# A hybrid diffusion block with a mixture of experts: h made in rows, a one-hot gather for the first item and a one-hot scatter for the last

## The chip, the cores and the metric

The kernel runs on one core of a Trainium2 chip. The metric is device time in microseconds (us) for one launch. The engines are TensorE (PE, matmuls; PEld is its weight load), VectorE (DVE), ScalarE (ACT), GpSimd (POOL) and SyncE (SP, which here only issues weight transfers). Each engine runs its own program in order; they meet at semaphores.

## The reference, cut to what matters

Two layers over 256 latent and 256 context tokens of width 1024, all in float32. The part that the change touches is the end of the second layer, on the 256 latent tokens alone:

```python
x = x + m_lat[2] * rms_norm(y_lat, g_post_mix)
h = rms_norm(x, g_pre_ffn) * (1 + scale) + shift          # modulate
logits = h @ w_router                                      # (256, 8)
top_val, top_idx = lax.top_k(logits, 2)
weights = jax.nn.softmax(top_val, axis=-1)
gates = sum(one_hot(top_idx, 8) * weights[..., None], axis=-2)
for e in range(8):
    out = out + gates[..., e:e+1] * ((silu(h @ w_gate[e]) * (h @ w_up[e])) @ w_down[e])
x = x + m_lat[5] * rms_norm(out, g_post_ffn)
```

An expert has 3584 hidden units: 42 MB of weights each, 336 MB for eight.

## The kernel before

**Weights.** SP loads every weight matrix in slots of 1 MB (`raw`, six buffers). For full precision at a fast matmul form, ACT rounds a slot to `whi` (`hi`, L633) and DVE makes `wlo` = raw - whi (`lo`, L909); both have three buffers. A product of TensorE is three matmuls (L1350 to L1352): high by high, low by high, high by low. Activations are split in the same way, into `hh` and `hl`. `MOE_S` is the number of the first expert slot; `split_to(s)` on ACT and on DVE splits all slots up to s.

**Items.** Tokens are routed to items: an item is one expert with at most 128 token slots; items 0 to 7 are the experts, further items (up to 3) take what is beyond 128 tokens of an expert. In this execution there are eight. Every item has 7 chunks of 512 hidden units. A chunk is `gate_up` (4 slots, 48 products' matmuls), `down` of the chunk before it (2 slots, 24 matmuls) and `turn_chunk` (four transposes of m_h). ACT, DVE, TensorE and POOL each run a loop over all items but the last; the last is written out behind it.

**The way in.** When the second attention's output projection is done (`project` on WOUT1_S), ACT and DVE split the expert slots up to MOE_S+2, then make the residual (`resid_roots`, `resid`), then the norm: DVE scales x by 1/rms to `m_tmp` (L952), TensorE transposes it (L1387), DVE applies coefficient and shift per column from PSUM into `m_mod` (L962), h turned. The router product (L1720) has m_mod as the stationary side and `w_router` (8 columns) as the moving one. h is transposed back (L1725) and copied to `h_row` by ACT and DVE. DVE picks the two experts, TensorE ranks the tokens with a triangular matrix (L1730 to L1734) and spreads the output gate (`broadcast_gate`, L1395), DVE computes the rows (`place_i`) and the list of items (`table`, signalled by `route_ready`). POOL scatters h_row with four indirect DMAs (L596) to `sent_dram`, loads item 0 back to `x_item` (L599) and later each next item; TensorE turns x_item (`turn_tokens`, L1740), ACT makes hh (L847), DVE hl (L1290), and the first chunk starts.

**The way out.** ACT copies an item's y to `y_item` in the first chunk of the next one; POOL stores it to `made_dram`. After the last item's copy and store POOL gathers both choices of each token (L618), DVE weights and adds them (L1335, L1337), and the last residual and the output follow.

Of the kernel before, what the change touches and what calls it, by code (L numbers as in the profile page):

```python
# [6 lines left out]
P = 128  # L7
D = 1024
KD = D // P
# [3 lines left out]
LAT_TILES = SEQ // P  # L13
# [148 lines left out]
def build(nc, a):  # L162
    with ExitStack() as ctx:
# [68 lines left out]
        with ExitStack() as s:  # L232
# [7 lines left out]
            m_h = sb("m_h", [P, N], F32, s)  # L240
            m_hth = sb("m_hth", [P, 4, P], F32R, s)
# [31 lines left out]

        def x_tile(t):
            return x_lat[:, t, :] if t < LAT_TILES else x_ctx[:, t - LAT_TILES, :]
# [12 lines left out]
        norms = [sems(f"norm{i}", "root xn xt t1 hi lo") for i in range(5)]  # L288
        router = sems("router", "logits back exp ex sel rank row place")
# [258 lines left out]
        def _(pool):  # L548
# [44 lines left out]
            pool.wait_ge(router["row"], 2)  # L593
# [5 lines left out]
            pool.dma_start(x_item[:], sent_dram[0:P, :]).then_inc(x_landed, 16)  # L599
# [13 lines left out]
            store_made(last, y_stored)  # L613
            store_made(last + 1, last_stored)
# [8 lines left out]
        def _(act):  # L623
# [209 lines left out]
            load_table(ACT.Sqrt)  # L833
            split_to(MOE_S + 2)
            resid_roots(resids[3], 2, lambda i: (mixed, TILES + i) if i < LAT_TILES - 1 else used(WOUT1_S + 3), lambda i: bank_pair(2 * i))
# [39 lines left out]
            silu_chunk(MOE_S + 1, 0, 0)  # L875
            act.wait_ge(route_ready, 1)
# [24 lines left out]
        def _(dve):  # L901
# [303 lines left out]
            attention(attns[1], odd_plan, o_p, o_pt)  # L1205
            split_to(MOE_S + 2)
            resid(resids[3], (0, 1), ((gates[3]["sb"], 1),), lambda i: bank_pair(2 * i), m_gate, m_tmp)
            scale, modulate, split = norm_parts(norms[4], (0, 1), 1, 1, m_tmp, m_mod, (0, 4))
# [7 lines left out]
            dve.wait_ge(router["logits"], 2)  # L1216
            chain.add(dve.tensor_copy(logits[:], ps[:, 6, 0:16].rearrange("p (t e) -> p t e", e=EXPERTS)))
# [6 lines left out]
            dve.tensor_tensor(gw[:, :, 0:1], top[:, :, 1:2], top[:, :, 0:1], ALU.subtract).then_inc(router["exp"], 1)  # L1224
            chain.wait()
            chain.add(dve.tensor_copy(top_f[:], top_i[:]))
            dve.wait_ge(router["ex"], 1)
            chain.add(dve.tensor_scalar(gw[:, :, 2:3], gw[:, :, 1:2], 1.0, None, ALU.add))
            chain.wait()
            chain.add(dve.reciprocal(gw[:, :, 2:3], gw[:, :, 2:3]))  # L1230
            chain.wait()
            chain.add(dve.tensor_tensor(gw[:, :, 3:4], gw[:, :, 1:2], gw[:, :, 2:3], ALU.mult))
# [3 lines left out]
            dve.tensor_tensor(sel[:], hot[:, :, 0, :], hot[:, :, 1, :], ALU.add).then_inc(router["sel"], 1)  # L1236
            chain.add(dve.memset(over[:], 0.0))
            dve.wait_ge(router["back"], 2)
            dve.tensor_copy(h_row[:, 1, :], bank_pair(4)).then_inc(router["row"], 1)

            dve.wait_ge(router["rank"], 1)
            chain.wait()
            chain.add(dve.tensor_scalar(over[:, 0, 4:12], ps[:, 6, 32:40], float(P), None, ALU.is_gt))
            for step in range(3):
# [5 lines left out]
                                        ps[:, 6, 16:32].rearrange("p (t e) -> p t e", e=EXPERTS).unsqueeze(2).to_broadcast([P, 2, 2, EXPERTS]),  # L1250
# [18 lines left out]
            chain.add(dve.tensor_scalar(place[:, 5, :], row, float(P), None, ALU.add))  # L1269
# [16 lines left out]
                              ALU.add).then_inc(route_ready, 1)  # L1286

# [28 lines left out]
            product_chunk(MOE_S + 3, 0, 0)  # L1316
            dve.wait_ge(route_ready, 1)
            last = dve.value_load(table[0:1, ITEM_COLS:ITEM_COLS + 1], min_val=EXPERTS - 1, max_val=ITEMS_MAX - 1)

            def item_steps(i):  # L1320
                for c in range(1, CHUNKS_O):
                    step(i * CHUNKS_O + c - 1)

# [4 lines left out]
            item_steps(last)  # L1328
# [3 lines left out]
            turned(end)  # L1332
            for t in range(2):
                dve.wait_ge(returned[t], 32)
                chain.add(dve.tensor_scalar(made_choice(0, t), made_choice(0, t), gw[:, t, 2:3], None, ALU.mult))  # L1335
                chain.wait()
                dve.scalar_tensor_tensor(m_tmp[:, t, :], made_choice(1, t), gw[:, t, 3:4], made_choice(0, t), ALU.mult,  # L1337
                                         ALU.add).then_inc(combined, 1)
# [4 lines left out]
        def _(pe):  # L1343
# [379 lines left out]
            for i in range(2):  # L1723
                for k in range(KD):
                    ins = pe.transpose(ps[:, 2 + 2 * i + k // 4, (k % 4) * P:(k % 4 + 1) * P], m_mod[:, i, k, :], ident)  # L1725
# [105 lines left out]
```

## Time and profile before

| | |
|---|---|
| time, 3 runs | 1969.49 to 1971.56 us, median 1969.67 |
| profiled execution | span 1968.2 us, time 1970.2 us |
| mean granted clock of TensorE | 0.971 of full |
| busy: PE, DVE, ACT, POOL | 93%, 68%, 56%, 4% of the span |
| HBM | 512 MB read, 24 MB written |

The span is what the profile records, from the first to the last instruction of the engines; the time beside it is that of the same execution as the runs are timed. The granted clock is the share of 2.4 GHz: 1.00 is 2.4 GHz and 0.50 is 1.2 GHz. Busy shares are means over stages with different limits, and a wait is put down to the engine that came last.

### The profile page before, as it was taken

The numbers are of one execution on the slowest core, as the hardware profiler recorded it, in microseconds if no ns is written. First come the engines' busy times: TensorE is split into PE (matmuls) and PEld (weight loads), VectorE is DVE, ScalarE is ACT, GpSimd is POOL, SyncE is SP. The second block draws the span as 40 slices with busy tenths as digits, with TensorE's granted clock in tenths as the row PEclk, the third lists the DMA queues.
The fourth block names the chain that finished last, engine by engine and source line by source line (L and its number), as shares of the span: only waits on it lengthen the run. The fifth ranks groups of instructions, "written<-read, shape, count | busy, mean of one in ns | idle before, by whom it ended". The sixth has DMA issues, their size and how long they took to land.

```text
span 1968.2 us, 25700 instructions
## 1 busy us (share of the span) xinstructions
PE 1831.9 (93%) x9236; PEld 1462.0 (74%) x9236; DVE 1340.0 (68%) x1132; ACT 1096.5 (56%) x1033; POOL 80.3 (4%) x115
## 2 busy tenths in 40 slices
PE   4999988999999999878599999999999999999994
PEld 2756567788788888656478888888888888888883
DVE  2566537554654462364478888889888888988884
ACT  3234535434534351244277777777777777777773
POOL 2010003100000000030100000000000000000000
PEclk8999999999999999989599999999999999999997
DMA  9355877955365543332289999999999999999992
GB/s 351 132 230 221 308 205 237 331 190 192 129 214 186 178 155 111 118 60 70 97 304 387 369 388 363 390 374 376 385 360 392 376 375 381 365 389 357 386 376 103
DMA packets 262080, 536.86 MB, mean 273 GB/s; under 512 B 34208, under 2 KB 79440, under 8 KB 262016
## 3 DMA queue, kind: packets, MB, share of 16 engines
q1 hardware_dynamic: 236144, 502.85, 70.8%
q0 software_dynamic: 8464, 28.96, 4.3%
q10 hardware_dynamic: 17408, 4.20, 1.1%
q8 instruction: 40, 0.66, 0.1%
q14 instruction: 24, 0.20, 0.0%
HBM read 512.34 MB, written 23.59 MB: 272 GB/s over the span
## 4 chain that ended last, share of the span: by engine, by line
PE 87%; DVE 5%; ACT 3%; issue 2%; DMA 2%; POOL 0%; SPq 0%; ACTq 0%; POOLq 0%; DVEq 0%
PE ps L1350 25%; PE ps L1352 25%; PE ps L1351 25%; PE ps L1542 2%; PE ps L1561 2%; PE ps L1368 2%; PE ps L1768 1%; PE ps L1521 1%; DMA raw<-in_e_w_mod 1%; DVE wlo L909 1%; ACT whi L633 1%; PE ps L1576 1%; DVE neg_max L1046 1%; DVE f_mod L962 1%; PE ps L1387 1%
## 5 line engine op out<-in xcount | busy, mean ns | idle before, releaser
L909 DVE TENSOR_TENSOR wlo<-raw,whi 128x2048 fp32r<-128x2048 f32 x428 | 979.1, 2292 | 320.3 <-ACT whi L633 319.7
L633 ACT ACTIVATE whi<-raw 128x2048 fp32r<-128x2048 f32 x428 | 819.3, 1917 | 390.9 <-PE ps L1352 385.1
L1350 PE MATMUL ps<-whi,hh 128*128 128x512 f32 x1504 | 596.1, 396 | 17.6 <-DVE hl L971 6.7
L1352 PE MATMUL ps<-wlo,hh 128*128 128x512 f32 x1504 | 589.5, 392 | 0.0
L1351 PE MATMUL ps<-whi,hl 128*128 128x512 f32 x1504 | 588.5, 391 | 0.0
L1350 PEld LDWEIGHTS ps<-whi,hh 128*128 128x128 f32 x1504 | 284.6, 189 | 76.5 <-issue 14.1
L1352 PEld LDWEIGHTS ps<-wlo,hh 128*128 128x128 f32 x1504 | 284.2, 189 | 60.2
L1351 PEld LDWEIGHTS ps<-whi,hl 128*128 128x128 f32 x1504 | 284.6, 189 | 57.0
L1350 PE MATMUL ps<-whi,m_hth 128*128 128x512 f32 x448 | 177.8, 397 | 1.9 <-DVE m_htl L1300 1.9
L1352 PE MATMUL ps<-wlo,m_hth 128*128 128x512 f32 x448 | 177.8, 397 | 0.0
L1351 PE MATMUL ps<-whi,m_htl 128*128 128x512 f32 x448 | 177.6, 397 | 0.0
L1350 PEld LDWEIGHTS ps<-whi,m_hth 128*128 128x128 f32 x448 | 84.5, 189 | 22.1 <-DVE wlo L909 2.1
L1351 PEld LDWEIGHTS ps<-whi,m_htl 128*128 128x128 f32 x448 | 84.6, 189 | 20.5
L1352 PEld LDWEIGHTS ps<-wlo,m_hth 128*128 128x128 f32 x448 | 84.5, 189 | 20.4
L1350 PE MATMUL ps<-whi,f_hth 128*128 128x512 f32 x176 | 69.8, 397 | 6.4 <-issue 3.4
L1352 PE MATMUL ps<-wlo,f_hth 128*128 128x512 f32 x176 | 69.7, 396 | 0.0
L1351 PE MATMUL ps<-whi,f_htl 128*128 128x512 f32 x176 | 69.5, 395 | 0.0
L386 ACT ACTIVATE qkv<-ps,neg_max 128x512 f32<-128x512 f32 (+1 forms) x64 | 36.6, 577 | 45.3 <-DVE sink_arg L1052 25.0
L700 ACT ACTIVATE f_hth<-ps 128x512 fp32r<-128x512 f32 x22 | 13.1, 597 | 74.6 <-PE ps L1464 74.6
L1368 PE MATMUL ps<-raw,cond 128*32 128x512 f32 x384 | 47.9, 617 | 5.0 <-DMA raw<-in_e_w_mod 5.0
L1046 DVE TENSOR_REDUCE neg_max<-ps 128x2 f32<-128x1024 f32 (+1 forms) x48 | 49.6, 1036 | 1.2 <-PE ps L1521 0.7
L695 ACT ACTIVATE f_silu<-ps 128x512 f32<-128x512 f32 x22 | 13.1, 596 | 63.5 <-PE ps L1352 63.4
(215 smaller groups left out, 1470.3 us busy)
## 6 DMA issues: line engine op xcount, KB each, us to landing
raw<-in_o_w_gate SPq DMA_DIRECT2D x224, 512.0 KB, 5.3
raw<-in_o_w_up SPq DMA_DIRECT2D x224, 512.0 KB, 5.7
raw<-in_o_w_down SPq DMA_DIRECT2D x224, 512.0 KB, 5.1
raw<-in_e_w_mod SPq DMA_DIRECT2D x48, 512.0 KB, 9.0
raw<-in_o_w_mod SPq DMA_DIRECT2D x48, 512.0 KB, 6.3
raw<-in_e_w_gate SPq DMA_DIRECT2D x44, 512.0 KB, 3.8
raw<-in_e_w_up SPq DMA_DIRECT2D x44, 512.0 KB, 4.7
raw<-in_e_w_down SPq DMA_DIRECT2D x44, 512.0 KB, 4.3
```

Of the source, the lines that this page charges most:

```text
L386: ins = act.activation(buf(p, at % 2, i)[:, 0:n], ps[:, 2 * (at % 2) + i, 0:n], ACT.Exp, bias=neg_max[:, g % 2, h:h + 1], accum_out=exp_su ...
L633: act.activation(whi[:, n % SPLIT, :], raw[:, s % RAW, :], ACT.Copy).then_inc(hi_ready, 1)
L909: dve.tensor_tensor(wlo[:, n % SPLIT, :], raw[:, s % RAW, :], whi[:, n % SPLIT, :].bitcast(F32), ALU.subtract).then_inc(lo_ready, 1)
L962: ins = dve.tensor_scalar(mod_tile[:, i % 2, k, :], ps[:, banks[i % len(banks)] + k // 4, (k % 4) * P:(k % 4 + 1) * P], coef_a[:, layer, w ...
L1046: ins = dve.tensor_reduce(nm, ps[:, 2 * (at % 2):2 * (at % 2) + 2, 0:n], AX_X, ALU.max, negate=True)
L1350: pe.matmul(out, lh, rh, start=start, stop=False)
L1351: pe.matmul(out, ll, rh, start=False, stop=False)
L1352: return pe.matmul(out, lh, rl, start=False, stop=stop)
L1368: ins = pe.matmul(ps[COND * c:COND * (c + 1), bank, :], cond[:, k, :], raw[:, s % RAW, c * N:(c + 1) * N], start=(k == first), stop=(k == ...
L1387: ins = pe.transpose(ps[:, banks[i % len(banks)] + k // 4, (k % 4) * P:(k % 4 + 1) * P], xn[:, i % 2, k * P:(k + 1) * P], ident)
L1542: ins = pe.transpose(ps[:, 4 + i, b * P:(b + 1) * P], buf(p, at % 2, i)[:, b * P:(b + 1) * P], ident)
L1561: ins = pe.matmul(ps[DH * i:DH * (i + 1), 6, P * (at % 4):P * (at % 4 + 1)], v, buf(pt, at % 2, i)[:, b * P:(b + 1) * P], start=(b == 0), ...
```

## The change

- ACT and DVE split up to MOE_S+1 before the residual and MOE_S+2 behind the norm.
- h is made in rows: TensorE spreads the coefficient and the shift over all partitions (into banks 4, 5 and 6, 7), DVE computes h_row = x * rstd * coefficient + shift, TensorE transposes h_row, ACT copies it to m_mod. L952, L962 and the transposes back are gone.
- The router product has `w_router` stationary and m_mod moving; the 8 x 256 result is copied by ACT to `o_sb` and transposed back in two pieces. The output gate is spread ahead of the rank products. The softmax of the two gates moves behind the routing arithmetic.
- Item 0 is gathered by a product: `m_pick(t)` is 1 where a token's rank equals the column and it chose expert 0; TensorE multiplies h_row by it straight into the turned layout. POOL's scatter stays, for items 1 and up.
- Last item: `slot` is a token's place in the last item (negative if it is in an earlier one), `others` is its gate where the choice lies in an earlier item and 0 else. In the first chunk of item 0 DVE makes `put` (one-hot times gate), TensorE turns it, ACT copies it to `put_t`. Rows of earlier items are gathered during the last item, and DVE combines them there (`combine`), after its chunks 3 and 5. At the end y is copied in two halves, multiplied by put_t into banks 6, 7 and 0, 1, and added to m_tmp. The last item is no longer stored and gathered.

```diff
@@ POOL
-            pool.dma_start(x_item[:], sent_dram[0:P, :]).then_inc(x_landed, 16)
...
-            store_made(last, y_stored)
-            store_made(last + 1, last_stored)
+            store_made(last, last_stored)
@@ ACT
+            split_to(MOE_S + 1)
+            resid_roots(resids[3], 2, ...)
+            for i in range(2):
+                act.wait_ge(resids[3]["x"], i + 1)
+                rms(x_tile(i), 4 + i, h_norm["root"])
+            load_table(ACT.Exp)
             split_to(MOE_S + 2)
-            resid_roots(resids[3], 2, ...)
-            norm_roots(norms[4], (0, 1), x_ready=(resids[3]["x"], 0))
-            load_table(ACT.Exp)
+            for i in range(2):
+                act.wait_ge(h_norm["turned"], i + 1)
+                act.activation(m_mod[:, i]..., bank_pair(2 * i), ACT.Copy).then_inc(h_norm["copied"], 1)
+            act.wait_ge(router["logits"], 2)
+            act.activation(o_sb[0:EXPERTS, 0:2 * P], ps[0:EXPERTS, 0, 0:2 * P], ACT.Copy).then_inc(router["copied"], 1)
+            gate(gates[4], m_gate, (0,), (4,))
...
             silu_chunk(MOE_S + 1, 0, 0)
+            act.wait_ge(router["turned"], 2)
+            act.activation(put_t[:]..., ps[:, 6, 0:2 * P], ACT.Copy).then_inc(router["copied"], 1)
...
-            act.wait_ge(*used(MOE_S + 5, end))
-            act.wait_ge(y_stored, last * 16 + 32)
-            act.activation(y_item[:], bank_pair(4), ACT.Copy).then_inc(y_copied, 1)
             load_table(ACT.Sqrt)
+            act.wait_ge(last_stored, 16)
+            for nh in range(2):
+                act.wait_ge(h_norm["spread"], 3 + nh)
+                act.activation(y_item[:, nh * N:(nh + 1) * N], ps[:, 4 + nh, :], ACT.Copy).then_inc(h_norm["copied"], 1)
@@ DVE
+            split_to(MOE_S + 1)
+            resid(resids[3], (0, 1), ...)
+            dve.wait_ge(h_norm["spread"], 2)
+            for i in range(2):
+                dve.wait_ge(h_norm["root"], i + 1)
+                chain.add(dve.reciprocal(rstd[:, 4 + i:5 + i], root[:, 4 + i:5 + i]))
+                chain.add(dve.scalar_tensor_tensor(h_row[:, i, :], x_tile(i), rstd[:, 4 + i:5 + i], bank_pair(4), ALU.mult, ALU.mult))
+                dve.tensor_tensor(h_row[:, i, :], h_row[:, i, :], bank_pair(6), ALU.add).then_inc(h_norm["row"], 1)
             split_to(MOE_S + 2)
-            resid(resids[3], (0, 1), ...)
-            scale(0)
-            scale(1)
-            modulate(0)
-            modulate(1)
...
+            for t in range(2):
+                dve.tensor_scalar(m_pick(t), const[:, C_IOTA:C_TRI], logits[:, t, 0:1], sel[:, t, 0:1], ALU.is_equal,
+                                  ALU.mult).then_inc(router["picked"], 1)
...
+            chain.add(dve.tensor_scalar(others[:, 0:1], over[:, 3, 11:12], -float(P), -float(P * (EXPERTS - 1)), ALU.mult, ALU.add))
+            chain.add(dve.tensor_scalar(slot[:], row, others[:, 0:1], None, ALU.add))
+            chain.add(dve.tensor_scalar(others[:], slot[:], 0.0, None, ALU.is_lt))
+            chain.add(dve.scalar_tensor_tensor(place[:, 5, :], row, float(P), others[:], ALU.add, ALU.mult))
...
             product_chunk(MOE_S + 3, 0, 0)
+            for t in range(2):
+                for c in range(2):
+                    x = 2 * t + c
+                    chain.add(dve.tensor_scalar((put, second)[c][:, t, :], const[:, C_IOTA:C_TRI], slot[:, x:x + 1],
+                                                gw[:, t, 2 + c:3 + c], ALU.is_equal, ALU.mult))
+            dve.tensor_tensor(put[:], put[:], second[:], ALU.add).then_inc(router["picked"], 1)
...
+            def combine(t):
+                dve.wait_ge(returned[t], 32)
+                chain.add(dve.tensor_scalar(made_choice(0, t), made_choice(0, t), others[:, 2 * t:2 * t + 1], None, ALU.mult))
+                chain.add(dve.scalar_tensor_tensor(m_tmp[:, t, :], made_choice(1, t), others[:, 2 * t + 1:2 * t + 2],
+                                                   made_choice(0, t), ALU.mult, ALU.add))
...
             for t in range(2):
+                dve.wait_ge(h_norm["spread"], 5 + t)
+                dve.tensor_tensor(m_tmp[:, t, :], m_tmp[:, t, :], bank_pair(6 * t), ALU.add).then_inc(combined, 1)
@@ TensorE
+            for bank, at in ((4, lambda k: coef_a[:, 1, 1, k, 0:1]), (6, lambda k: mod[:, 1, 24 + k, 0:1])):
+                for k in range(KD):
+                    ins = pe.matmul(ps[:, bank + k // 4, (k % 4) * P:(k % 4 + 1) * P], at(k).to_broadcast([P, P]), ident, ...)
+                ins.then_inc(h_norm["spread"], 1)
...
-                    ins = pe.matmul(ps[:, 6, 8 * i:8 * i + 8], m_mod[:, i, k, :], w_router[:, k, :],
+                    ins = pe.matmul(ps[0:EXPERTS, 0, i * P:(i + 1) * P], w_router[:, k, :], m_mod[:, i, k, :],
...
+            pe.wait_ge(router["picked"], 2)
+            for k in range(KD):
+                for t in range(2):
+                    ins = pe.matmul(ps[:, 6 + k // 4, (k % 4) * P:(k % 4 + 1) * P], h_row[:, t, k * P:(k + 1) * P], m_pick(t),
+                                    start=(t == 0), stop=(t == 1))
+            ins.then_inc(x_turned, 1)
...
             turn_chunk(0)
+            pe.wait_ge(router["picked"], 3)
+            for t in range(2):
+                ins = pe.transpose(ps[:, 6, t * P:(t + 1) * P], put[:, t, :], ident)
+            ins.then_inc(router["turned"], 1)
+            pe.wait_ge(router["copied"], 2)
...
-            down(MOE_S + 4, end, end, False, True)
+            down(MOE_S + 4, end, end, False, True, halves=True)
+            for t in range(2):
+                for nh in range(2):
+                    pe.wait_ge(h_norm["copied"], 3 + nh)
+                    ins = pe.matmul(ps[:, 6 * t + nh, :], put_t[:, t, :], y_item[:, nh * N:(nh + 1) * N], start=True, stop=True)
+                ins.then_inc(h_norm["spread"], 1)
```

`halves=True` lets the last down product signal each half of y (512 columns) by itself.

## Rows read from the trace of the kernel before

**Rows 1.** Windows: span, then busy us by engine, clock, DMA share, GB/s
```profile
931.00:941.00 10.00, 0.00 (x0) 0.00 (x0) 7.97 (x9) 6.37 (x11) 0.00 (x0) 0.74 0.60 207
...
953.00:956.00 3.00, 3.00 (x15) 3.00 (x16) 1.82 (x15) 1.23 (x2) 0.00 (x0) 0.50 0.00 0
956.00:959.00 3.00, 3.00 (x27) 3.00 (x27) 2.28 (x9) 0.00 (x0) 0.00 (x0) 0.96 0.01 3
...
978.00:983.00 5.00, 4.86 (x12) 3.87 (x13) 0.04 (x1) 0.00 (x0) 0.00 (x0) 0.50 0.25 89
...
1000.00:1930.00 930.00, 930.00 (x4199) 764.41 (x4198) 816.91 (x445) 691.77 (x451) 6.94 (x13) 1.00 1.01 375
1936.00:1939.00 3.00, 3.00 (x8) 2.32 (x9) 0.00 (x0) 0.00 (x0) 0.00 (x0) 0.50 0.00 0
```

**Rows 2.** Timeline, 932 to 941: start, duration, instruction, idle before it and releaser
```profile
932.73 1.01 ACT L651 ACTIVATE o_sb<-ps 128x1024 f32<-128x1024 f32 x1
932.86 2.29 DVE L909 TENSOR_TENSOR wlo<-raw,whi 128x2048 fp32r<-128x2048 f32 x1 [3.14 <-ACT whi L633]
...
939.23 1.22 DVE L1001 TENSOR_TENSOR x_lat<-x_lat,m_tmp 128x1024 f32<-128x1024 f32 x1
```

**Rows 3.** Timeline, norm, router and routing, 941 to 962
```profile
941.37 3.68 PE L1387 MATMUL ps<-const,m_tmp 128*128 128x128 f32 x16 [10.55 <-DVE m_tmp L952]
...
946.17 6.96 PE L1720 MATMUL ps<-w_router,m_mod 128*128 128x8 f32 x32 [1.12 <-DVE m_mod L962]
...
952.98 3.53 PE L1725 MATMUL ps<-const,m_mod 128*128 128x128 f32 x16
953.17 0.17 DVE L1217 COPY logits<-ps 128x16 f32<-128x16 f32 x1 [4.59 <-PE ps L1720]
...
957.38 2.03 PE L1395 MATMUL ps<-const,coef_g 128*128 128x128 f32 x16
957.69 0.15 DVE L1243 TENSOR_SCALAR over<-ps 128x8 f32<-128x8 f32 x1
...
961.50 0.14 DVE L1285 TENSOR_SCALAR table<-over 1x1 int32<-1x1 f32 x1
```

**Rows 4.** Timeline, scatter, load back and first product, 961 to 979
```profile
961.03 1.05 POOL L596 DMA_INDIRECT sent_rows<-h_row,place_i  x1 [69.68 <-DVE place_i L1268]
...
975.76 1.02 ACT L847 ACTIVATE hh<-ps 128x1024 fp32r<-128x1024 f32 x1 [13.77 <-PE ps L1740]
...
976.82 1.22 DVE L1290 TENSOR_TENSOR hl<-ps,hh 128x1024 fp32r<-128x1024 f32 x1 [15.17 <-ACT hh L847]
...
978.14 0.77 PE L1350 MATMUL ps<-whi,hh 128*128 128x512 f32 x1 [2.42 <-issue]
```

**Rows 5.** Timeline, first chunk to second, 987 to 996
```profile
987.45 3.72 ACT L633 ACTIVATE whi<-raw 128x2048 fp32r<-128x2048 f32 x2 [0.44 <-issue]
...
991.85 0.69 DVE L1296 TENSOR_TENSOR m_h<-m_silu,ps 128x512 f32<-128x512 f32 x1 [3.91 <-PE ps L1352]
...
995.33 0.50 PE L1350 MATMUL ps<-whi,hh 128*128 128x512 f32 x1 [2.08 <-DVE wlo L909]
```

**Rows 6.** Timeline, a chunk's end late in the last item
```profile
1929.97 2.28 DVE L909 TENSOR_TENSOR wlo<-raw,whi 128x2048 fp32r<-128x2048 f32 x1
...
1933.34 0.60 PE L1768 MATMUL ps<-const,m_h 128*128 128x128 f32 x4
```

**Rows 7.** Timeline, the way out, 1943 to 1965
```profile
1943.36 1.02 ACT L895 ACTIVATE y_item<-ps 128x1024 f32<-128x1024 f32 x1 [8.78 <-PE ps L1352]
...
1955.19 0.75 DVE L1335 TENSOR_SCALAR m_mod<-m_mod,gw 128x1024 f32<-128x1024 f32 x1 [19.61 <-DMA h_row<-made_rows,back_i]
1955.98 1.28 DVE L1337 SCALAR_TENSOR_TENSOR m_tmp<-h_row,gw,m_mod 128x1024 f32<-128x1024 f32 x1
...
1963.88 1.22 DVE L1001 TENSOR_TENSOR x_lat<-x_lat,m_mod 128x1024 f32<-128x1024 f32 x1
```

**Rows 8.** Timeline, second attention, two float32 score products side by side
```profile
861.31 1.13 PE L1526 MATMUL ps<-o_k,o_q 64*128 64x512 f32 x4 [1.16 <-ACT o_p L386]
```

More of the change, by code:

```diff
@@ L240, in build @@
             m_h = sb("m_h", [P, N], F32, s)
+            put = sb("put", [P, 2, P], F32, s)
+            put_t = sb("put_t", [P, 2, P], F32, s)
+            second = sb("second", [P, 2, P], F32, s)
+            slot = sb("slot", [P, 4], F32, s)
+            others = sb("others", [P, 4], F32, s)
             m_hth = sb("m_hth", [P, 4, P], F32R, s)
@@ L287, in build @@
         st = sems("set", "vt silu_c vec coef0 coef1 pool")
-        norms = [sems(f"norm{i}", "root xn xt t1 hi lo") for i in range(5)]
-        router = sems("router", "logits back exp ex sel rank row place")
+        norms = [sems(f"norm{i}", "root xn xt t1 hi lo") for i in range(4)]
+        h_norm = sems("h_norm", "spread root row turned copied")
+        router = sems("router", "logits copied turned exp ex sel rank picked place")
         gates = [sems(f"gate{i}", "bc sb") for i in range(5)]
@@ L592, in _ @@
             pool.wait_ge(router["place"], 1)
-            pool.wait_ge(router["row"], 2)
+            pool.wait_ge(h_norm["row"], 2)
             for t in range(2):
@@ L875, in _ @@
             silu_chunk(MOE_S + 1, 0, 0)
+            act.wait_ge(router["turned"], 2)
+            act.activation(put_t[:].rearrange("p t n -> p (t n)"), ps[:, 6, 0:2 * P], ACT.Copy).then_inc(router["copied"], 1)
             act.wait_ge(route_ready, 1)
@@ L1721, in _ @@
                                     start=(k == 0), stop=(k == KD - 1))
                 ins.then_inc(router["logits"], 1)
+            pe.wait_ge(router["copied"], 1)
             for i in range(2):
-                for k in range(KD):
-                    ins = pe.transpose(ps[:, 2 + 2 * i + k // 4, (k % 4) * P:(k % 4 + 1) * P], m_mod[:, i, k, :], ident)
-                ins.then_inc(router["back"], 1)
+                ins = pe.transpose(ps[:, 0, 256 + EXPERTS * i:256 + EXPERTS * (i + 1)], o_sb[0:EXPERTS, i * P:(i + 1) * P],
+                                   ident[0:EXPERTS, 0:EXPERTS])
@@ L1734, in _ @@
-            pe.matmul(ps[:, 6, 32:40], ones[:], sel[:, 1, :], start=False, stop=True).then_inc(router["rank"], 1)
-            broadcast_gate(gates[4], 1, 1, (0,), 0)
+            pe.matmul(ps[:, 0, 272:280], tri, sel[:, 0, :], start=True, stop=True)
+            pe.matmul(ps[:, 0, 280:288], ones[:], sel[:, 0, :], start=True, stop=False)
+            pe.matmul(ps[:, 0, 280:288], tri, sel[:, 1, :], start=False, stop=True)
+            pe.matmul(ps[:, 0, 288:296], ones[:], sel[:, 0, :], start=True, stop=False)
@@ L1737, in turn_tokens @@
+            pe.matmul(ps[:, 0, 288:296], ones[:], sel[:, 1, :], start=False, stop=True).then_inc(router["rank"], 1)
+            pe.wait_ge(router["picked"], 2)
+            for k in range(KD):
+                for t in range(2):
+                    ins = pe.matmul(ps[:, 6 + k // 4, (k % 4) * P:(k % 4 + 1) * P], h_row[:, t, k * P:(k + 1) * P], m_pick(t),
+                                    start=(t == 0), stop=(t == 1))
+            ins.then_inc(x_turned, 1)
             def turn_tokens(i):
-                pe.wait_ge(x_landed, i * 16 + 16)
+                pe.wait_ge(x_landed, i * 16)
@@ L1775, in step @@
                 turn_chunk(turn + 1)
-            pe.wait_ge(router["place"], 1)
-            turn_tokens(0)
             pe.wait_ge(ht_hi, 1)
```

84 lines of the change are left out of this document (49 added, 35 removed).

## The prediction

> **What bounds the kernel now.** I read first the windows, stretch by stretch: where TensorE is idle or at a low clock. From 1000 to 1930 us TensorE is busy for all of 930 us at the full clock [rows 1]: the eight expert items are bound by it, DMA and VectorE are behind it, and no edit beside it pays there. So what counts is the time around that block: the way into it (from 931, when the output projection of the second attention ends, to the first expert product at 978.14) and the way out (from 1943 to 1968.2). The timeline of both shows a chain without cover. Way in: two residual tiles wait behind a weight slot's split on ACT and DVE [rows 2]; then norm, transposes, router, transposes back, routing on DVE up to 961.5 [rows 3]; then four scatters on POOL from 961.03, a load back, eight transposes, and hh and hl, 17 us in all [rows 4]. Way out: the copy of y at 1943.36, its store, four gathers, and DVE only at 1955.19; the last residual add starts at 1963.88 [rows 7].
>
> **Way in: norm.** The slot MOE_S+2 is split after the residuals instead of before. ACT now runs root 0 when the projection's first tile is done, one tile-half (12 products of 0.22 us, 2.7 us) before 930.8, and root 1 from 930.9, in place of 932.73. A root takes 1.4 us (1.01 for the square [rows 2], an estimate of 0.4 for its sum and the root), a residual tile on DVE 2.6 us (0.1 + 1.28 + 1.22) [rows 2, 7]. DVE: tile 0 from 929.8 to 932.5, tile 1, released by root 1 at 932.3, to 935.1. Before it was 940.45: 5.3 us gained. h is then made on DVE in rows, per tile a reciprocal, one pass of 1.28 and one of 1.22, so 2.6 us: 937.9 and 940.5. The two spreads of shift and scale (16 matmuls of two passes each, 4 us by L1395's 16 passes in 2.03 [rows 3]) run under the residuals to 935. What goes is, per tile, a scaling (0.75 by L1335 [rows 7]) and 8 DVE pieces out of PSUM.
>
> **Way in: router.** Transposes of tile 0 at 938, of tile 1 at 940.6, each 8 in some 1.0 us at the high clock (4 take 0.60 [rows 6]) and 1.8 at the low one (16 in 3.68 [rows 3]). ACT has MOE_S+2's split (1.92) from 938.2 to 940.1 first, so copy 0 ends at 941.1, under tile 1's transposes. Router products: 2 x 8 matmuls, two passes each, as before 32 passes; only the operands are swapped. L1720 shows 0.217 us a pass at the low clock with 8 moving columns, L1395 0.12 at the high clock with 128 (16 in 2.03 with the last one's drain) [rows 3]; so 128 moving columns cost 0.12 to 0.22, 1.9 to 3.5 us a tile. Clock: TensorE fell to 1.2 GHz some 5 us after it went idle at 931, stood low through L1387 and L1720 and rose at 956 during the transposes L1725 [rows 1, 3]. In the new order it has work until 935, then gaps; I take it low from 939 and high again after one dense tile of 128-column router products: transposes to 942.5, tile 0 to 946.0, tile 1 to 947.9. Then the copy of 8x256 (0.4), two transposes (0.3) and hops: DVE starts routing at 948.8 instead of 953.17 [rows 3].
>
> **Way in: routing and gather.** DVE has ten small operations from there to sel; 23 of them ran from 957.69 to 961.64, 0.17 each [rows 3], so 1.7 (the three gate ones that stood between leave): 950.5. TensorE meanwhile spreads gates[4] (16 passes, 2.0 us, now ahead of the rank products) to 950.8; rank products 1.2: 952.0. DVE copies ranks and makes two one-hot picks of 128x128, estimate 0.8 (three operations, little over the 0.17, and the hop): 952.8. The gather is 16 matmuls, 32 passes: 3.8 us at the high clock, 7.0 at the low, so 956.7; hh 1.02 to 957.8. DVE after the picks: those 23, 4.0 us, and 3 more small ones and the four of the gates, 1.4 with their hops: 958.2. So DVE by a little ends last; hl 1.22, first product at 959.6. Before 978.14 [rows 4]: **18.5 us gained**. The scatters, their wait and the load of item 1 now lie beside the first chunk; that load has until chunk 3, some 50 us.
>
> Bounds: the high clock throughout gives 957.0; the low one throughout (router 949.4, gate spread 3.5, gather 7.0) 965.3.
>
> One rule speaks against this route. The Trainium skill (TensorE: Matmul & The Clock Gate, Part 4: PE-mode transpose) says that transposes do not count as work that brings the full clock. Here the clock rose after 3 us in which only L1725's transposes ran, though 7 us of router passes stood before them. By the rule the clock stays low longer and the start is nearer 965; by the row, 959.6.
>
> **Start of the chunks: clock.** Over the 5 us after 978 there were 12 products, where 0.22 each gives 22: 2.2 lost. In the new order only 3 us of idle lie ahead; I take the case of 1936 to 1939, 8 in place of 13, 1.2 lost [rows 1]: **1.0 gained** (0 to 2.2).
>
> **The new wait at the first handover.** Before, ACT split the next two slots from 987.45 under TensorE's products, and TensorE stood 2.08 us until DVE, free after m_h, had made wlo at 995.3 [rows 5]. Now ACT waits first for the transposed put. After m_h DVE makes four 128x128 scaled one-hots and a sum of 128x256 (0.7 + 0.45); TensorE 2 transposes 0.4; ACT a copy of 256 columns 0.4 (an estimate from 1.02 for 1024 [rows 7]); its register load 0.45 [rows 5]; then hi 1.92 and lo 2.29, which nothing covers any more. From the end of m_h (992.5) that is 6.75: product at 999.3 instead of 995.33, **3.9 lost** (3.3 to 4.9, by one-hots of 0.1 to 0.33 each). Queued behind ACT's wait are the splits of MOE_S+4 and +5, and DVE and TensorE wait for both. The standstill of about 5 us is longer than the 2 us between 1933.94 [rows 6] and the low stretch from 1936, so **1.2 more** (0 to 2.2) for the clock.
>
> **Last item.** DVE takes the sum of earlier choices after chunks 3 and 5: 0.75 + 1.28 = 2.03 each [rows 7]. At such a place wlo of the next slot is done at 1932.26 and TensorE wants it after its four transposes, about 1933.7 [rows 6]: slack 1.4. So 0.7 lost each, **1.4** (0 to 3); later slots have 2.7 - 2.29 = 0.4 us of slack each and win it back. Their gathers start 45 us earlier (copy of y in chunk 1) and needed 11.8 us when uncovered [rows 7].
>
> **Way out.** The last product ends at about 1943.25, just ahead of the copy of y [rows 7]. The first half of y is copied under the last six products (1.4 us), the second by 1943.9. Put products: 4 matmuls of two passes of 512 columns; L1526 has two such pairs side by side in 1.13 [rows 8], so 0.43 to 0.55 a pass, 0.86 a matmul: t = 0 ready at 1945.0, t = 1 at 1946.7. DVE adds each (1.22) to 1946.3 and 1948.0; ACT's root of tile 0 is done by 1947.8 and tile 1's at 1949.5; residual 0 to 1950.7; last add from 1952.2. Before 1963.88: **11.7 gained** (10.5 if a pass takes 0.55; 8.3 at the low clock). What follows, the output's DMA, stays.
>
> **Sum.** -18.5 - 1.0 + 3.9 + 1.2 + 1.4 - 11.7 = -24.7 us. The profiled execution has span 1968.2 and time 1970.2; the median shown is 1969.67, 0.5 below, inside their spread. 1969.67 - 24.7 = 1945.0. I count a difference under 0.2% (3.9 us) as no difference.
>
> **Rivals.**
> 1. Low clock through router, gate spread and gather: start at 965.3, 5.7 later: 1950.7. For it: low for 15 us before although TensorE was nearly always busy [rows 3]. Against: those router passes moved 8 columns. 0.18. (The rule of the Trainium skill named above leads here too.)
> 2. High clock throughout, or cheaper handover: start 957.0 (2.6) and no second fall (1.2): 1941.2. For it: 4 us of new matmuls up to 935. 0.12.
> 3. The scatter now crosses the weight stream: 2 MB of scatter, 0.5 MB store and 0.5 MB load, while 1 MB slots go at one per 2.7 us with the DMA share at 1.01 [rows 1]. Were it all to delay slots, 3 MB x 2.7 = 8 us, less the six slots ahead (16 us of cover): 0, or up to 5 if the cover is not full: 1950. 0.07.
> 4. Slower by one mechanism: in the last item DVE waits for the gathered rows ahead of its next lo. If the store and the gathers, now amid the weight stream, come after that point, DVE stops, and with it TensorE. It costs nothing up to 45 us of round trip; from 45 + 24.7 = 70 us the gain is gone, and from 74 the kernel is slower. Uncovered it was 11.8. At 80 us the stall is 35: 1980. 0.02.
> 5. The change does not do what it says on one side: DVE's arithmetic or a wait (last_stored) keeps one end's old length, so only 11.7 or 13 of the 24.7 come: 1957. The waits are met long before, so 0.03.
>
> The forecast case (1942 to 1949) has 0.58. Own range 1942 to 1949; with rivals 1 to 3, 1940 to 1953. Faster by over 0.2%: 0.96; same 0.02; slower 0.02.
>
> **What would show it.** First expert product at 957 to 965; hl's start set by DVE, not ACT; a TensorE gap of about 6 us after the first chunk's transposes, ended by wlo; no new gap in the seven items between; two gaps under 1 us in the last item; last DVE add 9 to 10 us after the last product instead of 21. It is wrong if the first gap is not there, if the gather costs over 7 us, or if the last item waits for returned rows.

## The result, and the profile after

The changed kernel takes 1947.8 us (median of 4 runs, 1943.64 to 1948.32) against 1969.58 (1968.74 to 1971.56) before: ratio 0.989, 95% interval 0.9876 to 0.9903. The forecast was 1945.0, in a range of 1940 to 1953. The profiled execution has span 1946.6, 21.6 less than before.

The output projection's last products come 3.15 us later than before in this execution, in a part that the change does not touch (see the table). So 3.15 is taken off when a time below is set beside one of before.

The timeline of the way in after the change, which answers to [rows 2] to [rows 4]:

```profile
934.30 1.22 DVE L1016 TENSOR_TENSOR x_lat<-x_lat,m_tmp 128x1024 f32<-128x1024 f32 x1
...
937.00 1.23 DVE L1016 TENSOR_TENSOR x_lat<-x_lat,m_tmp 128x1024 f32<-128x1024 f32 x1
...
940.93 1.97 PE L1770 MATMUL ps<-const,h_row 128*128 128x128 f32 x8 [3.38 <-DVE h_row L1230]
...
945.47 4.74 PE L1776 MATMUL ps<-m_mod,w_router 128*8 128x128 f32 x32
...
950.24 0.37 ACT L852 ACTIVATE o_sb<-ps 8x256 f32<-8x256 f32 x1 [3.64 <-PE ps L1776]
...
951.00 0.17 DVE L1235 COPY logits<-ps 128x16 f32<-128x16 f32 x1 [5.28 <-PE ps L1781]
...
954.28 0.60 DVE L1256 TENSOR_SCALAR m_silu<-const,logits,sel 128x128 f32<-128x128 f32 x2
...
954.94 3.84 PE L1797 MATMUL ps<-m_silu,h_row 128*128 128x128 f32 x32 [0.98 <-DVE m_silu L1256]
...
958.81 1.02 ACT L859 ACTIVATE hh<-ps 128x1024 fp32r<-128x1024 f32 x1 [3.20 <-PE ps L1797]
...
960.07 1.22 DVE L1323 TENSOR_TENSOR hl<-ps,hh 128x1024 fp32r<-128x1024 f32 x1
...
961.39 0.77 PE L1397 MATMUL ps<-whi,hh 128*128 128x512 f32 x1 [2.61 <-issue]
```

hh is done at 959.83, and DVE comes to hl from its arithmetic at 960.07: DVE is last by a hair. The windows, columns as in [rows 1]:

```profile
941.00:943.50 2.50, 1.90 (x8) 1.49 (x8) 2.46 (x3) 2.49 (x4) 0.00 (x0) 0.50 0.00 0
...
946.00:950.00 4.00, 4.00 (x31) 2.90 (x28) 0.00 (x0) 0.60 (x1) 0.00 (x0) 0.79 0.74 257
950.00:959.00 9.00, 7.33 (x62) 6.83 (x60) 5.78 (x38) 3.17 (x6) 0.85 (x1) 1.00 0.01 3
...
961.30:965.00 3.70, 3.61 (x9) 2.92 (x10) 0.00 (x0) 0.00 (x0) 1.42 (x2) 0.54 0.94 369
...
982.00:985.00 3.00, 2.79 (x7) 2.22 (x8) 3.00 (x3) 2.83 (x3) 0.00 (x0) 0.50 0.40 66
```

The clock was low in the transposes, rose inside the router products, was full in the gather, and low again at the start of the first chunk and of the second. The handover, which answers to [rows 5]:

```profile
974.18 0.69 DVE L1329 TENSOR_TENSOR m_h<-m_silu,ps 128x512 f32<-128x512 f32 x1 [3.88 <-PE ps L1399]
974.79 0.34 DVE L1353 TENSOR_SCALAR put<-const,slot,gw 128x128 f32<-128x128 f32 x1
...
975.93 0.43 DVE L1356 TENSOR_TENSOR put<-put,second 128x256 f32<-128x256 f32 x1
976.42 0.44 PE L1850 MATMUL ps<-const,put 128*128 128x128 f32 x2 [0.83 <-DVE put L1356]
976.89 0.38 ACT L889 ACTIVATE put_t<-ps 128x256 f32<-128x256 f32 x1 [7.55 <-PE ps L1850]
977.92 5.51 ACT L640 ACTIVATE whi<-raw 128x2048 fp32r<-128x2048 f32 x3 [0.65 <-issue]
979.86 6.70 DVE L924 TENSOR_TENSOR wlo<-raw,whi 128x2048 fp32r<-128x2048 f32 x3 [3.50 <-ACT whi L640]
982.21 0.80 PE L1397 MATMUL ps<-whi,hh 128*128 128x512 f32 x1 [5.36 <-DVE wlo L924]
```

This is the serial chain of the forecast: put, transposes, copy, hi, lo, product; TensorE stands 5.36 us where it stood 2.08. The last item and the way out, which answer to [rows 6] and [rows 7]:

```profile
1868.04 0.75 DVE L1362 TENSOR_SCALAR m_mod<-m_mod,others 128x1024 f32<-128x1024 f32 x1
...
1868.82 1.29 DVE L1364 SCALAR_TENSOR_TENSOR m_tmp<-h_row,others,m_mod 128x1024 f32<-128x1024 f32 x1
...
1872.37 0.50 PE L1397 MATMUL ps<-whi,hh 128*128 128x512 f32 x1 [0.35 <-DVE wlo L924]
...
1932.12 0.60 ACT L911 ACTIVATE y_item<-ps 128x512 f32<-128x512 f32 x1 [5.84 <-PE ps L1399]
...
1933.26 3.69 PE L1880 MATMUL ps<-y_item,put_t 128*128 128x512 f32 x8
...
1935.34 1.22 DVE L1385 TENSOR_TENSOR m_tmp<-m_tmp,ps 128x1024 f32<-128x1024 f32 x1 [9.57 <-PE ps L1880]
...
1942.30 1.22 DVE L1016 TENSOR_TENSOR x_lat<-x_lat,m_mod 128x1024 f32<-128x1024 f32 x1
```

Every profile can be cut at six events: the last L1350 product of the output projection (called A), the first expert product, the first m_h, the second chunk's first product, the second m_h, the last m_h, the last L1350 product, the span's end. In us, each time from the start of one event to the start of the next:

| kernel | A at | to first product | to m_h | to 2nd chunk | to 2nd m_h | to last m_h | to last product | to end |
|---|---|---|---|---|---|---|---|---|
| before | 929.98 | 48.16 | 13.71 | 3.48 | 12.65 | 921.40 | 13.00 | 25.82 |
| changed | 933.13 | 28.26 | 12.79 | 8.03 | 14.07 | 923.28 | 13.01 | 14.03 |
| e1 item 0 by DRAM | 932.30 | 41.58 | 12.95 | 8.03 | 14.17 | 923.43 | 13.00 | 14.04 |
| e2 last item by DRAM | 930.80 | 30.39 | 11.16 | 3.48 | 12.67 | 922.06 | 11.47 | 26.37 |
| e3 split first | 930.88 | 33.15 | 12.55 | 8.02 | 13.98 | 923.42 | 12.99 | 14.01 |
| e4 router moving | 927.96 | 32.14 | 12.72 | 8.03 | 14.04 | 923.38 | 12.99 | 14.04 |
| e5 put early | 931.83 | 28.25 | 13.02 | 3.48 | 14.28 | 923.27 | 11.48 | 13.99 |
| e6 combine late | 931.52 | 28.24 | 12.78 | 8.02 | 14.09 | 922.05 | 11.47 | 14.03 |
| e7 e5 and e6 | 933.04 | 30.39 | 11.44 | 3.48 | 14.27 | 922.05 | 13.00 | 14.03 |
| e8 e7 with fillers | 933.99 | 26.30 | 11.44 | 3.48 | 14.26 | 922.05 | 11.47 | 14.01 |
| e9 changed, gap filled | 933.35 | 28.25 | 12.76 | 8.02 | 12.65 | 923.28 | 11.47 | 14.02 |
| e10 e8, both gaps filled | 933.68 | 26.29 | 11.48 | 3.47 | 12.68 | 922.05 | 11.46 | 13.99 |
| e11 lo ahead | 932.30 | 26.31 | 11.72 | 1.93 | 12.67 | 922.05 | 11.47 | 14.05 |

In the text, the start is the stretch from A to the first product, and the handover is the one from the first m_h to the second chunk. Two kinds of number stand in the table. Those that work and waits set repeat to some hundredths (8.03, 3.48, 923.28 or 922.05, 14.03). Those behind a gap of TensorE take one of a few values, 1.5 to 2.2 us apart, by the clock: 28.25 or 30.39, 11.2 to 13.0, 12.65 or 14.1, 11.47 or 13.0. A adds up all such gaps ahead of it, and spreads over 6 us. One such place is seen by the windows, before and after:

```profile
700.00:735.00 35.00, 31.54 (x236) 30.13 (x237) 26.79 (x37) 20.34 (x27) 0.00 (x0) 1.00 0.39 122
```
```profile
700.00:735.00 35.00, 30.96 (x212) 29.69 (x213) 25.92 (x36) 20.39 (x25) 0.00 (x0) 0.90 0.38 121
```

The same code made 24 matmuls less in the same 35 us at a mean clock of 0.90. With the two traces laid side by side, instruction by instruction on ACT, the changed kernel is 0.57 us behind at 720 and 3.27 us behind at 735: that is 2.7 of the 3.15. In the windows of this stretch the clock is 1.00 in the kernel before and in e2, e3 and e4, and 0.90 to 0.95 in all others.

### The profile page after: what moved, and what is told of

Its sections match the earlier page's. It is cut to its first block, busy times and chain, and to the rows that moved or that the text cites. A ratio compares the mean times of both kernels' runs of the same rounds, so it can differ in the third digit from the quotient of the medians.

```text
span 1946.6 us, 25802 instructions
## 1 busy us (share of the span) xinstructions
PE 1841.3 (95%) x9288; PEld 1467.2 (75%) x9288; DVE 1342.5 (69%) x1131; ACT 1098.5 (56%) x1037; POOL 83.6 (4%) x113
## 4 chain that ended last, share of the span: by engine, by line
PE 88%; DVE 5%; ACT 3%; issue 2%; DMA 1%; ACTq 0%; SPq 0%; DVEq 0%
PE ps L1397 26%; PE ps L1399 25%; PE ps L1398 25%; PE ps L1589 2%; PE ps L1608 2%; PE ps L1415 2%; PE ps L1568 1%; PE ps L1835 1%; DVE wlo L924 1%; ACT whi L640 1%; DMA raw<-in_e_w_mod 1%; DVE neg_max L1061 1%; PE ps L1623 1%; DVE f_mod L977 1%; PE ps L1573 1%
```

## The experiments

Every kernel ran beside the kernel before on the same chip; the ratio is to that. The four or five runs of one kernel lie 1.5 to 9.5 us apart, so a median does not settle a difference of 1 or 2 us; the cuts of the table do, and where they rest on one profile the text says what in them is chance.

**e1: item 0 through DRAM again.**
```diff
-            pe.wait_ge(router["picked"], 2)      # and the 16 gather matmuls, and DVE's m_pick
+            pool.dma_start(x_item[:], sent_dram[0:P, :]).then_inc(x_landed, 16)
...
+            turn_tokens(0)
```


> The changed kernel, but item 0 goes through DRAM again: no one-hot pick and no gather product; after the scatter POOL loads x_item and TensorE turns it. Theory (the chain of the way in is serial, and the DRAM round costs what it cost before): in the kernel before the first expert product came 18.0 us after place_i was written (960.17 to 978.14); in the changed kernel place_i is written at about 957.3 minus the 0.6 us of the picks, so the first product comes at about 974.7 instead of 961.4, 13 us later, plus 1 us of low clock in the first chunk: +14 us against the changed kernel. Rival (the scatter is faster now that it starts earlier, or DVE's arithmetic is what the start waits for): under +10 us.

Measured: 1961.19 us, 13.4 over the changed kernel (ratio to before 0.9944, 0.9927 to 0.9961). The start moved from 28.26 to 41.58, by 13.3; the other stretches stay within 0.2 us. POOL and TensorE in it:

```profile
956.83 1.05 POOL L605 DMA_INDIRECT sent_rows<-h_row,place_i  x1 [62.10 <-DVE place_i L1283]
...
965.06 0.60 POOL L608 DMA_DIRECT2D x_item<-sent_rows  x1 [3.36 <-DMA sent_rows<-h_row,place_i]
...
969.49 1.97 PE L1795 MATMUL ps<-const,x_item 128*128 128x128 f32 x8 [16.35 <-DMA x_item<-sent_rows]
```

So 13.3 of the 19.9 us of the way in are the gather; the other 6.6 are the norm and the router. Of these, e3 and e4 take back the later split and the router's operands; no run takes back the norm made in rows by itself.

**e2: last item through DRAM again.**
```diff
-            store_made(last, last_stored)
+            store_made(last, y_stored)
+            store_made(last + 1, last_stored)
...
-            # put, second, put_t, slot, others, combine, the put products and their waits
+            # as before: copy of y, store, four gathers, weight and add at the end
```


> The changed kernel, but the last item is stored and gathered through DRAM and combined at the end as before: no put, no transposes of it, no combine inside the last item. Theory: the way out gets 11.8 us longer, but the wait at the first handover (4.6 us), the low clock behind it (1.4 us) and the two stops in the last item (0.6 us each) go: +4.5 us against the changed kernel. Rival (the handover would be as long without put, since the slots' splits set it): +10 to +12 us.

Measured: 1951.53, 3.7 over the changed kernel (0.9909, 0.9892 to 0.9925); from A to the end 4.1 more. The end is 12.3 longer, but the handover is back at 3.48, and 1.40 and 1.22 go behind it. The rival is out: put sets the handover. So 7.2 us of the gain at the end are given back: 5.95 at and behind the first handover, 1.22 in the last item. The start at 30.39, the first chunk at 11.16 and the last one at 11.47 are the clock's other values, not the edit's.

**e3: MOE_S+2 split ahead of the residuals.**
```diff
-            split_to(MOE_S + 1)
+            split_to(MOE_S + 2)
```
(on ACT and on DVE, and the later split_to(MOE_S + 2) dropped)

> The changed kernel, but MOE_S+2 is split ahead of the residuals again on ACT and DVE. Theory: the second residual tile ends 9.6 us after the projection instead of 4.3, so the first product comes 5.3 us later, all of it in the time; nothing is won back, since the split was hidden in its new place: +5.3 us (4.5 to 6.5 with the clock). Rival (the split in its new place delays ACT's copies of the turned h by as much): +0 to +2 us.

Measured: 1952.27, 4.5 over (0.9903, 0.988 to 0.9926); start at 33.15, 4.9 later, where 5.3 was expected. The clock makes the difference: in this profile the router products take 4.27 us instead of 4.74. The split stands on both engines ahead of the residual tiles, as in [rows 2]:

```profile
933.76 2.29 DVE L923 TENSOR_TENSOR wlo<-raw,whi 128x2048 fp32r<-128x2048 f32 x1 [3.14 <-ACT whi L640]
...
940.12 1.22 DVE L1015 TENSOR_TENSOR x_lat<-x_lat,m_tmp 128x1024 f32<-128x1024 f32 x1
```

**e4: the router's operands as before.**
```diff
-    ins = pe.matmul(ps[0:EXPERTS, 0, i * P:(i + 1) * P], w_router[:, k, :], m_mod[:, i, k, :], ...)
+    ins = pe.matmul(ps[:, 0, 256 + EXPERTS * i:256 + EXPERTS * (i + 1)], m_mod[:, i, k, :], w_router[:, k, :], ...)
```


> The changed kernel, but the router product again has h stationary and the 8 columns of w_router moving; the copy of the logits and the two small transposes go. Theory A (passes with 8 moving columns do not bring the full clock, those with 128 do): TensorE stays at 1.2 GHz through the router, 32 passes in 7.0 us instead of 4.7, and in the gate spread and perhaps the start of the gather; the saved copy and transposes are 0.8 us; first product 1.5 to 6 us later. Rival B (the clock does not depend on the form of the passes): router 4.7 us or less, first product 0.8 us earlier.

Measured: 1953.54, 5.7 over (0.9919, 0.9902 to 0.9935); start at 32.14, 3.9 later. Theory A:

```profile
940.17 6.83 PE L1774 MATMUL ps<-w_router,m_mod 128*128 128x8 f32 x32
946.85 3.38 PE L1440 MATMUL ps<-const,coef_g 128*128 128x128 f32 x16
...
952.22 5.46 PE L1790 MATMUL ps<-m_silu,h_row 128*128 128x128 f32 x32 [0.97 <-DVE m_silu L1254]
```

and its windows:

```profile
946.00:948.00 2.00, 2.00 (x10) 2.00 (x11) 0.86 (x8) 0.00 (x0) 0.00 (x0) 0.50 0.00 0
948.00:950.00 2.00, 2.00 (x13) 2.00 (x12) 0.60 (x5) 0.00 (x0) 0.00 (x0) 0.58 0.00 0
```

TensorE was busy without a gap from 940.17 to 950.2. The granted clock was 0.50 in every window from 938 to 948 and 0.58 in the next, so it rose at about 949.7, in the last passes of the gate spread. The order of operands was forecast to be worth nothing in itself, and the start is 3.9 us later without it. Not all of that is the order: the gather's 5.46 instead of 3.84 stands in e7 too, with the new order. The other 2.3 are (2.1 in the router and 1.3 in the gate spread, less the copy and the two transposes that go).

**e5: put made and turned under the first chunk.**
```diff
             item_tokens(0)
+            # DVE: the four one-hots and their sum, here and not behind m_h
...
             def gate_up(s, turns, puts=False):
                 for bank in range(2):
+                    if bank and puts:            # TensorE, between the two banks of the first chunk
+                        pe.wait_ge(router["picked"], 3)
+                        for t in range(2):
+                            ins = pe.transpose(ps[:, 6, t * P:(t + 1) * P], put[:, t, :], ident)
+                        ins.then_inc(router["turned"], 1)
...
             hi(MOE_S + 3)
+            act.wait_ge(router["turned"], 2)
+            act.activation(put_t[:]..., ps[:, 6, 0:2 * P], ACT.Copy).then_inc(router["copied"], 1)
             silu_chunk(MOE_S + 1, 0, 0)
```


> The changed kernel, but DVE makes put right behind hl, TensorE turns it in the middle of the first gate_up, and ACT copies it ahead of the first silu. Theory: the gap before the second chunk falls from about 8.0 us behind m_h to the 3.5 of the kernel before, and the clock does not fall there: 4.6 + 1.4 = 6 us faster than the changed kernel. Rival (the handover is late for another reason: code, register load, the scatter's traffic): under 2 us.

Measured: 1941.91, 5.9 under the changed kernel (0.986, 0.9844 to 0.9876). The handover is 3.48 as expected. The second half of the expectation missed: the stretch behind it stayed at 14.28.

```profile
973.10 0.69 DVE L1329 TENSOR_TENSOR m_h<-m_silu,ps 128x512 f32<-128x512 f32 x1 [4.11 <-PE ps L1399]
...
976.58 0.50 PE L1397 MATMUL ps<-whi,hh 128*128 128x512 f32 x1 [2.08 <-DVE wlo L924]
...
977.57 0.63 PE L1397 MATMUL ps<-whi,hh 128*128 128x512 f32 x1
```

The product at 977.57 takes 0.63 where the full clock gives 0.39: the clock fell after a gap as short as that of before. Only the 4.55 of the handover are therefore the edit's, less 0.2 for the transposes that now stand in the first chunk (13.02 for 12.79); 1.5 are the clock in the last chunk (11.48 for 13.01), which the edit does not touch.

**e6: combine behind the last split.**
```diff
-                    if combines and c in (3, 5):
-                        combine(c // 2 - 1)
...
             turned(end)
+            combine(0)
+            combine(1)
```


> The changed kernel, but DVE combines the rows of earlier items behind its last split and m_htl, while TensorE makes the last down product, instead of after chunks 3 and 5 of the last item. DVE stood idle there for 9.6 us and needs 4.1. Theory: the two stops go, 0.6 us each: 1.2 us faster. Rival: no difference that can be measured in the profile, or slower, if DVE is then late for the last add.

Measured: 1943.9 (0.9872, 0.9856 to 0.9889); the stretch to the last m_h is 922.05 instead of 923.28, 1.23 less, and the end is not longer (14.03). The four DVE operations end at 1926.88, and DVE still waits 4.08 for the put product. The median is 3.9 under the changed kernel: the rest is again the last chunk (11.47 for 13.01) and A.

**e7: both.** 

> Both of the two before together. Theory: the gains add, 7.2 us faster than the changed kernel (1940.6 by its median of 1947.8). Rival: one hides the other, under 5 us.

Measured: 1941.4 (0.9851, 0.9837 to 0.9865), 6.4 under the changed kernel: 3.48 and 922.05 stand together in the table, 5.8 us that add. The expected 7.2 held 1.4 for the clock behind the handover, which again did not come. The start fell on its slower value (30.39), which lies in part in the gather:

```profile
955.54 5.47 PE L1797 MATMUL ps<-m_silu,h_row 128*128 128x128 f32 x32 [0.98 <-DVE m_silu L1256]
```

**e8: fillers ahead of the transposes and of the first chunk.**
```diff
+            def fill(n, bank):
+                for _ in range(n):
+                    pe.matmul(ps[:, bank, 0:P], ident, ident, start=True, stop=True)
...
+                pe.wait_ge(resids[3]["x"], i + 1)
+                fill(12 if i == 0 else 6, 2 * i)
                 pe.wait_ge(h_norm["row"], i + 1)
...
             ins.then_inc(x_turned, 1)
+            fill(9, 2)
```


> The kernel with both moves, and TensorE multiplies the identity with itself into free banks where it waits: 12 matmuls ahead of the transposes of tile 0, 6 ahead of those of tile 1, 9 between the gather and the first product; the results are not read. Theory (the low clock in these stretches costs time on the path): the transposes take 1.0 us each instead of 2.0, the router 3.8 instead of 4.7, and the first chunk starts at the full clock and saves 1.3: 3 to 4 us faster than both moves alone. Rival (the fillers are late themselves, or do not hold the clock): 0 or slower.

Measured: 1936.04, 5.4 under e7 (0.9829, 0.9815 to 0.9843). Start at 26.30, 2.0 and 4.1 under the two values without. L1770 are the fillers (shown is the record of x24, two passes for each of the 12), then transposes, router products, gather:

```profile
938.24 2.84 PE L1770 MATMUL ps<-const 128*128 128x128 f32 x24
941.78 1.09 PE L1777 MATMUL ps<-const,h_row 128*128 128x128 f32 x8 [0.70 <-DVE h_row L1230]
...
945.45 3.66 PE L1783 MATMUL ps<-m_mod,w_router 128*8 128x128 f32 x32
...
953.83 3.84 PE L1804 MATMUL ps<-m_silu,h_row 128*128 128x128 f32 x32 [0.98 <-DVE m_silu L1256]
```

1.09 for 1.97, 3.66 for 4.74 of the changed kernel: the low clock had cost 2 us here, in e7 4. The first chunk, 11.44, is 1.35 faster than in the changed kernel and as fast as in e7. Up to the first m_h the fillers are thus worth 3.3 us against the changed kernel and 4.1 against e7. The other 1.5 under e7 are the last chunk (11.47 for 13.00), where nothing was filled.

**e9: the changed kernel, standstill at the handover filled.**
```diff
             ins.then_inc(router["turned"], 1)
+            fill(20, 3)
             pe.wait_ge(router["copied"], 2)
```


> The changed kernel as it is, but TensorE multiplies the identity with itself 20 times (40 passes, some 4.7 us, into a free bank, not read) in the standstill between the transposes of put and the second chunk. Theory (the 1.4 us behind the standstill is the clock, fallen while TensorE stood): the stretch from the second chunk's first product to its m_h falls from 14.0 to 14.3 us, seen in all runs that fell, to 12.65, the value of the kernel before; 1.4 us faster. Rival (it is the slots' splits, late behind the handover): unchanged 14.0.

Measured: 1945.34 (0.9872, 0.9857 to 0.9888). The handover takes 8.02 as before, and the stretch behind it 12.65: the 1.42 us were the clock, not the splits. (The other 1.5 against the changed kernel's profile are once more the last chunk, 11.47.)

```profile
976.86 4.63 PE L1803 MATMUL ps<-const 128*128 128x128 f32 x40
...
982.38 0.50 PE L1397 MATMUL ps<-whi,hh 128*128 128x512 f32 x1 [0.89 <-DVE wlo L924]
```

**e10: both small gaps filled too** (8 matmuls at the handover, 7 ahead of the last down product).

> The kernel with both moves and fillers, with 8 more filler matmuls between the first chunk's transposes and the second chunk (2.1 us of idle) and 7 between the last transposes and the last down product (1.9 us of idle). The clock fell in the first of these gaps in all three kernels with the early put (14.3 us behind it), though not in the kernel before nor in the one with the last item through DRAM (12.65), so it looks like chance; in the second gap it fell in 7 of 10 profiles (13.0 against 11.5 us from the last m_h to the last product). Theory: both now stay high, 1.6 us faster than without, and 1.5 in those executions in which the second fell: 1934. Rival (fillers delay the work by as much): no change.

The count in it should read 6 of 10 profiles for the second gap. Measured: 1935.94 (0.9827, 0.9813 to 0.984), as e8 by the median, so the expected 1934 did not come; but from A to the end it is 1001.4 instead of 1003.0: 12.68 in place of 14.26. That the filler keeps the clock high in the second gap is not shown: 11.46 here and 11.47 in e11 have it, but so have e2, e5, e6, e8 and e9 without it.

**e11: wlo of the next slot made ahead of m_h.**
```diff
+            lo(MOE_S + 4, 0)
             product_chunk(MOE_S + 3, 0, 0)
...
-                lo(s, turn)
+                if lead:
+                    lo(s, turn)
...
+                if trail:
+                    lo(s, turn + 1)
```
(`lead` is off in each item's first step, `trail` on in its last one; e8's fillers and the one ahead of the last down product are in, that at the handover is not)

> The kernel with both moves, the first fillers and the filler ahead of the last down product; and DVE splits slot MOE_S+4 ahead of the first m_h, where it stood idle 4.1 us, instead of behind it, and at the end of each item's last chunk for the next item. Theory: the gap of 2.1 us before the second chunk goes, and with it the fall of the clock there: from m_h to the second chunk's first product 1.4 us instead of 3.5, then 12.65: 3.7 us faster than both moves with fillers (1936.0), 1932.5. Rival (the split there makes m_h late, or the items' borders lose what the first wins, 7 borders): no gain.

Measured: 1932.82, the fastest (0.9807, 0.9793 to 0.982). From m_h to the second chunk 1.93 us, where 1.4 was expected, 12.67 behind it; the first chunk is 0.3 longer (11.72), and the borders of the items cost nothing (922.05).

```profile
968.12 2.29 DVE L924 TENSOR_TENSOR wlo<-raw,whi 128x2048 fp32r<-128x2048 f32 x1 [2.21 <-ACT whi L640]
970.33 0.68 DVE L1329 TENSOR_TENSOR m_h<-m_silu,ps 128x512 f32<-128x512 f32 x1
...
972.26 0.49 PE L1401 MATMUL ps<-whi,hh 128*128 128x512 f32 x1 [0.54 <-issue]
```

## Why the prediction came out

The time lies in the range, 2.8 us above the forecast. From A to the end the kernel gained 24.75 us, and the forecast's terms give 24.7; that this is so close is in part luck, as 1.4 more on the way in stand against 0.65 less at the handover, 0.2 behind it and 0.65 in between. Term by term, from the table:

| term | forecast | measured |
|---|---|---|
| way in, to the first product | -18.5 | -19.9 |
| clock at the start of the chunks | -1.0 | -0.9 |
| wait at the first handover | +3.9 | +4.55 |
| clock behind it | +1.2 | +1.42 |
| two stops in the last item | +1.4 | +1.23 (e6) |
| way out | -11.7 | -11.8 |
| all stretches between, to the last m_h | 0 | +0.65 |
| everything ahead of the change | 0 | +3.15 |
| sum | -24.7 | -21.6 |

- **The way in** was right as a chain. The splits' new place gave 5.4 by the residuals' times (938.23 - 3.15 = 935.08; forecast 935.1), and e3 shows 4.9 of it in the start, 5.4 with its faster router products put back. The gain is 1.4 larger than forecast. Half of it is the clock, which rose earlier in the router products: 4.74 us for both tiles, forecast 5.4. From the first routing operation to hl it was 9.07 us, forecast 9.4; the rest is smaller pieces.
- **The price of the swapped operands** was read wrongly. The working took the two forms as equal at an equal clock, which they are (0.21 a pass in e4, 0.21 to 0.23 forecast), and named the 8 columns only as an argument in rival 1. e4 shows what the order is worth: with the old form TensorE is as busy, but the clock stays at 1.2 GHz through all 32 passes, as it did in the kernel before, and the start is some 2.3 us later.
- **The rule on transposes.** In the kernel before, the clock rose after 3 us of transposes alone, behind 7 us of router passes [rows 1, 3]; in e4 the same passes were followed by the gate spread, ordinary matmuls, and the clock rose after 2.8 us of them. The transposes did here what the gate spread did. The Trainium skill (TensorE: Matmul & The Clock Gate, Part 4: PE-mode transpose) says that transposes do not count as work that brings the full clock. That does not fit the trace of the kernel before. The start nearer 965 that the prediction took from the rule did not come; at the old A it would have been 958.2.
- **The handover** was the right mechanism, mis-sized by 0.65. The prediction's own terms from the end of m_h add up to 6.61 us, not 6.75, and 7.34 were measured (974.87 to 982.21): the one-hots and their sum take 1.5 instead of 1.15, ACT's register load 0.65 instead of 0.45, and small waits the rest. e2 and e5 both take the handover away and both leave 3.48.
- **The clock behind it.** That it was the clock is shown (e9). The reason given, that the standstill is longer than the gap of before, is not: in e5, e7 and e8 it fell behind a gap of 2.1 us, in the kernel before and in e2 it did not. What decides between the two outcomes stays open; with the gap filled it did not fall (e9, e10). So the 1.2 came near the 1.42 without its reason having been borne out, and that is luck.
- **The last item.** The profile shows TensorE idle for 0.35 us at each of the two stops, but from one m_h to the next these chunks take 17.58 us instead of 16.96, 0.62 more, and e6 gives the same 0.6 each. The forecast was 0.7.
- **The way out** was right to 0.1 in its sum and to 0.2 at each step. Moved by the 9.81 us between the two last products, DVE's first add starts at 1945.15 (forecast 1945.0) and the last one at 1952.11 (forecast 1952.2).
- **Rivals.** The scatter did not delay the weights: with it ahead of the first chunk (e1) the handover and the stretch behind it are 8.03 and 14.17, with it beside the first chunk (changed) 8.03 and 14.07. The gathers of the last item were issued from 1831.2 to 1837.5 and read at 1868.0, so rival 4 had 20 us and more in hand. e4 comes near rival 1: its start would have been at 962.1 at the old A, where the rival says 965.3. None of them was the case.
- **The rest.** What the forecast had no term for, and what makes its error, is A, 3.15 us later, 2.7 of it by the clock between 720 and 735 us, long before the change. That this is chance is not shown: there is one profile of the kernel before, and of the twelve of kernels with the change eleven have A later, by 0.8 to 4.0 us. Whether the changed program shifts it stays open. The 0.65 us over 55 chunks, about 0.01 each, is in all kernels made from the changed one; its cause stays open.

## What to carry to other kernels

A one-hot product in place of a round through DRAM is worth the round (13 and 12 us here), but its own matrix has to be made somewhere: ask which engine's queue it is put ahead of. Here it stood ahead of the splits that TensorE needs next and gave back 6 of 12 us; moved under a chunk, where all three engines had room, it cost 0.2 to 0.3 us (first chunk 13.02 for 12.79, and 11.44 for the 11.16 of e2). At the edges of a loop that is bound by one engine, look for work queued ahead of that engine's next operand. Where two runs of one kernel differ by microseconds, cut the profile at fixed events before comparing.

## What the runs showed of the hardware

- 9.5 us of gapless passes, 6.8 of them the router products in their old form, ran at 1.2 GHz (e4, 940.17 to 949.7); in the new form the clock rose within the router products (changed kernel).
- Matmuls whose results nobody reads pay where they hold the clock: 3.3 us against the changed kernel and 4.1 against e7 up to the first m_h for 27 of them (e8), 1.4 behind the handover for 20 (e9).
- Behind a gap of TensorE of 2 us the clock fell in some profiles and not in others: behind the one of 2.08 us at the handover in 3 of 5 (14.3 or 12.65 us to the second m_h), behind the one of 1.88 us ahead of the last down product in 6 of 11 (13.0 or 11.47). A, 930 us into the kernel, lies anywhere in 6 us over the thirteen profiles; how much of that is the clock was followed up in one stretch alone (2.7 us).
